# Gated DeltaNet heads: diagonal blocks folded before they are replicated, sums of squares as column tiles, a ring of masked blocks

## What was changed

Eight edits in `Delta` and `delta_stage`:
1. The diagonal blocks: DVE masks `wt` to them, sums over the eight blocks of a row (`tensor_reduce`), and SP writes the resulting 128 x 144 tile twice to DRAM, both directions; then it reads them replicated, with 16 as the slowest dimension instead of 8.
2. Sums of squares give 32 rows for each third of the columns, in one bank; root and reciprocal work on 96 x 384; `spread` (three products over 32 rows) brings the result back to 128 rows in PSUM.
3. Eight masked blocks are made before `substitute` of direction 1 (POOL), in two buffers and in the places of raw q and of v; after that five of them are a ring.
4. The last product of the finished output moves to POOL (`gated`), before `substitute`.
5. Convolution of v moves into the slots 0 to 6 of direction 1, its silu to slot 7.
6. `expand` of direction 1 moves to slot 5 and its turns to slots 6 to 8; `tt` of direction 1 shares a place with the output sum.
7. DVE convolves q at the head's start, around the keys' product; the queries' norm is one product behind `expand` of direction 0.
8. ACT splits panel 3 after the exponentials and the output's square instead of before; POOL splits panel 4 after `substitute`; silu and square of q stand before the copy of v.

```diff
-        self.t, self.tt = [t0, self.v_tok], [sb("tt0", [P, T]), self.raw["v"]]
+        self.t, self.tt = [t0, self.v_tok], [tt0, self.osum]
-        self.bm = [sb(f"bm{i}", [P, TW]) for i in range(2)]
+        self.bm = [sb(f"bm{i}", [P, TW])[:] for i in range(2)]
+        self.bm += [t[:, i * TW:(i + 1) * TW] for t in (self.raw["q"], self.vf) for i in range(3)]
...
+TURN = 6
+RING = 5
+def mask_buffer(n):
+    return n if n < RING + NB else (n - RING - NB) % RING
+def mask_before(n):
+    return n - (RING + NB if n < 2 * RING + NB else RING)
...
                 for d in range(2):
-                    sp.wait_ge(wt_ready, 2 * h + (d + 1))
-                    for b in range(NK):
-                        lines = slice(b * BASE, (b + 1) * BASE)
-                        sp.dma_start(s.blocks_dram[d, b].rearrange("n m c -> m n c"),
-                                     by_block(dn.wt[d])[lines, :, lines]).then_inc(a_out, 16)
-                    sp.wait_ge(a_out, 32 * NK * h + 16 * NK * (d + 1))
-                    sp.dma_start(dn.rep[d][:].rearrange("p n m c -> p (n m c)"),
-                                 s.blocks_dram[d].rearrange("b (o n) m c -> b o (n m c)", o=1
-                                                            ).to_broadcast([NK, BASE, NT * BASE * BASE])
+                    sp.wait_ge(wt_ready, 6 * h + 3 * (d + 1))
+                    copies = s.blocks_dram[d].rearrange("(b r) (m x) -> r b m x", r=2, m=BASE)
+                    for r in range(2):
+                        sp.dma_start(copies[r], dn.part[d][:].rearrange("p n c -> p (n c)")).then_inc(a_out[d], 16)
+                for d in range(2):
+                    sp.wait_ge(a_out[d], 32 * h + 32)
+                    sp.dma_start(dn.rep[d][:].rearrange("p m n c -> p (m n c)"),
+                                 s.blocks_dram[d].rearrange("b (o x) -> b o x", o=1
+                                                            ).to_broadcast([2 * NK, BASE // 2, NT * BASE * BASE])
                                  ).then_inc(rep_full[d], 16)
...
+                def gated(h):
+                    pool.wait_ge(post_step, 2 * h)
+                    mul(dn.osum[:], dn.osum[:], dn.silu_z[:]).then_inc(y_done, 1)
                 split(h, 3)
-                masked(0, 0)
-                masked(0, 1)
+                for c in range(RING + NB):
+                    masked(0, c)
+                if not first:
+                    gated(h)
+                substitute(pool, 1, h)
+                for c in range(RING + NB, SLOTS):
+                    masked(0, c)
                 split(h, 4)
-                substitute(pool, 1, h)
-                for c in range(2, SLOTS):
-                    masked(0, c)
...
-            def sums(g, t):
+            def sums(bank, t):
                 for i in range(TT):
-                    mm = pe.matmul(psum[:, 3 * g + i, 0:TW], s.ones[:], t[:, i * TW:(i + 1) * TW],
+                    mm = pe.matmul(psum[32 * i:32 * i + 32, bank, 0:TW], s.ones[:, 0:32], t[:, i * TW:(i + 1) * TW],
                                    start=True, stop=True)
+            def spread(t):
+                for i in range(TT):
+                    rows = slice(32 * i, 32 * i + 32)
+                    mm = pe.matmul(psum[:, 3 + i, 0:TW], dn.first[rows, :], t[rows, 0:TW], start=True, stop=True)
...
                 tile(2, 0)
-                pe.wait_ge(l2k_read, h + 1)
+                pe.wait_ge(recip, 2 * h + 1)
+                spread(dn.raw["v"]).then_inc(l2_full, 1)
+                if not first:
+                    pe.wait_ge(post_act, 2 * h - 1)
+                    sums(6, dn.osq).then_inc(post_full, 1)
+                tile(2, 1, 0, KC // 2)
                 pe.wait_ge(kn_ready, h + 1)
                 nine(1, lambda n: blk(dn.kn, n), lambda n: blk(dn.kn, n)).then_inc(grp_full, 1)
-                tile(2, 1)
+                tile(2, 1, KC // 2, KC)
                 tile(2, 2)
+                pe.wait_ge(sq_ready["q"], h + 1)
+                sums(7, dn.kd[0]).then_inc(l2_full, 1)
...
-                    if 4 <= c < 4 + NB:
-                        turn_of(1, c - 4)
+                    if TURN <= c < TURN + NB:
+                        turn_of(1, c - TURN)
...
-                split(h, 3)
                 for d in range(2):
                     act.wait_ge(dec_ready, 2 * h + (d + 1))
                     act.activation(dn.pt[d][:], dn.rows[d][:], ACT.Exp).then_inc(decay_act, 1)
                 if not first:
                     square_o(h)
+                split(h, 3)
...
+            def blocks_of(d, h):
+                dve.tensor_tensor(dn.wt[d][:], dn.wt[d][:], dn.pt[d][:], ALU.mult).then_inc(wt_ready, 1)
+                dve.tensor_tensor(dn.ub[d][:].rearrange("p (n w) -> p n w", w=P), by_block(dn.wt[d]),
+                                  mask(dn.diag[:], NT), ALU.mult).then_inc(wt_ready, 1)
+                dve.tensor_reduce(dn.part[d][:], dn.ub[d][:].rearrange("p (n b c) -> p n c b", b=NK, c=BASE),
+                                  AX.X, ALU.add).then_inc(wt_ready, 1)
...
+                recip_k(h + 1)
+                for m in range(2):
+                    conv("q", dn.qn, h + 1, h, m)
+                norm_k(h + 1)
+                if not first:
+                    recip_o(h)
+                for m in range(2, 7):
+                    conv("q", dn.qn, h + 1, h, m)
                 for d in range(2):
-                    dve.wait_ge(decay_act, 4 * h + (d + 3))
-                    dve.tensor_tensor(dn.wt[d][:], dn.wt[d][:], dn.pt[d][:], ALU.mult).then_inc(wt_ready, 1)
+                    blocks_of(d, h)
+                if not first:
+                    norm_o(h)
+                recip_q(h)
                 substitute(dve, 0, h)
                 expand(dve, 0, h)
+                norm_q(h)
...
-                        if d == 0 and c == 1:
-                            dve.wait_ge(conv_step["v"], 7 * h + 7)
+                        if d == 0 and c == TURN - 1:
+                            dve.wait_ge(y_stored, 16 * h + 16)
                             expand(dve, 1, h)
-                        if d == 0 and c in NORM_Q:
-                            norm_q(NORM_Q.index(c))
+                        if d == 1 and c < 7:
+                            conv("v", dn.vf, h + 1, h, c)
```

More of the change, by code:

```diff
@@ L1548, in __init__ @@
         self.unit = sb("unit_blocks", [P, BASE])
+        self.first = sb("first_of_rows", [P, P])
         self.low = sb("neg_masks", [P, 2, P], BF16)
@@ L1589, in _ @@
             sp.wait_ge(stored, 16)
-            for t, name in ((dn.level, "level"), (dn.low, "low"), (dn.diag, "diag"), (dn.unit, "unit"),
+            for t, name in ((dn.level, "level"), (dn.low, "low"), (dn.diag, "diag"), (dn.unit, "unit"), (dn.first, "first"),
                             (dn.conv, "conv_dn"), (dn.onorm, "onorm")):
@@ L2004, in _, with tile @@
             pe.wait_ge(sq_ready["k"], 1)
-            sums(1, dn.raw["v"]).then_inc(l2k_full, 1)
+            sums(3, dn.raw["v"]).then_inc(l2_full, 1)
             def body(h, first, more):
-                def tile(j, t):
+                def tile(j, t, k0=0, k1=KC):
                     buf = (p0 + j) % 2
-                    if t == 0:
+                    if t == k0 == 0:
                         pe.wait_ge(s.split_low.sem, 4 * h + (p0 + j + 1))
-                    for k in range(KC):
+                    for k in range(k0, k1):
                         mm = three_products(pe, psum[:, t, 0:TW], s.wh[buf][:, k * P:(k + 1) * P],
@@ L2076, in d_of @@
                         read(READ_Z)
+                        pe.wait_ge(qn_ready, h + 1)
                     if n >= 3:
@@ L2200, in square, with root @@
                 act.activation(sq[:], t[:], ACT.Square).then_inc(sq_ready[n], 1)
+            def root(to, bank, scale):
+                return act.activation(to[0:32 * TT, 0:TW], psum[0:32 * TT, bank, 0:TW], ACT.Sqrt, scale=float(scale),
+                                      bias=s.eps[0:32 * TT, 0:1])
             def norm_k(i):
-                act.wait_ge(l2k_full, i)
-                act.activation(tiled(dn.raw["v"][:]), banks(s, 1), ACT.Sqrt, scale=float(D), bias=s.eps[:, 0:1]
-                               ).then_inc(l2k_read, 1)
+                act.wait_ge(l2_full, 4 * i - 3)
+                root(dn.raw["v"], 3, D).then_inc(l2k_read, 1)
             def square_o(h):
@@ L2210, in square_o, with root_o @@
                 act.activation(dn.osq[:], dn.osum[:], ACT.Square).then_inc(post_act, 1)
-            def root_o(h):
-                act.wait_ge(post_full, h)
-                act.activation(tiled(dn.osq[:]), banks(s, 1), ACT.Sqrt, scale=float(D // P),
-                               bias=s.eps[:, 0:1]).then_inc(post_act, 1)
+            def root_o(h, bank):
+                act.wait_ge(post_full, 2 * h - 1)
+                root(dn.osq, bank, D // P).then_inc(post_act, 1)
             split(0, 1)
@@ L2265, in body @@
                 act.sem_inc(grp_read, 1)
```

(15 more changed lines are left out.)

157 lines of the change are left out of this document (83 added, 74 removed).

## What the kernel has to compute

```
q = l2norm(silu(conv(q))) * 128**-0.5;  k = l2norm(silu(conv(k)));  v = silu(conv(v))
a_mat = where(strict, beta * (k k^T) * decay, 0) + eye
u, w  = triangular_solve(a_mat, [v * beta, k * (beta * exp(gc))])
scan over chunks: v_new = u - w S;  o = qg S + (q k^T * decay) v_new;  S = S * g_last + kd^T v_new
out = rmsnorm(o_forward + o_backward) * silu(z)
```

## Where the time went without the edit

| | us |
|---|---|
| median of 3 runs | 4006.91 (4004.53 to 4014.75) |
| profiled execution, its own time | 4018.73 |
| its span, first to last instruction | 4017.0 |
| busy: PE / PEld / DVE / ACT / POOL | 3387.3 / 3249.3 / 1953.1 / 1046.4 / 1073.5 |

### Its profile

One profiled execution on the slowest core, in us unless ns is written; L12 is line 12 of the kernel. 1 busy time (PEld: TensorE's weight loads), 2 busy tenths in 40 slices (PEclk: granted clock), 3 DMA queues, 4 the chain that ended last, 5 costly groups with the idle time before them and its releaser, 6 DMA issues. The chain is left out here.

```text
span 4017.0 us, 52218 instructions
## 1 busy us (share of the span) xinstructions
PE 3387.3 (84%) x20166; PEld 3249.3 (81%) x20166; DVE 1953.1 (49%) x2815; ACT 1046.4 (26%) x1573; POOL 1073.5 (27%) x773
## 2 busy tenths in 40 slices
PE   3974898999999996776868668696779899999996
PEld 2961788999999996676868668586779799999996
DVE  8759545643343358435454554645554423222227
ACT  3235432211111112423333233433330311111110
POOL 2223002211221113252342434334251311111110
PEclk8996899999999998888989889898989999999998
DMA  4420101211211211312122121221312111111111
GB/s 166 176 81 5 55 17 68 79 64 64 80 65 62 80 68 63 83 25 55 36 44 56 38 63 24 55 44 41 62 49 90 37 43 43 40 45 43 38 43 69
DMA packets 119444, 236.85 MB, mean 59 GB/s; under 512 B 28189, under 2 KB 76989, under 8 KB 116285
## 3 DMA queue, kind: packets, MB, share of 16 engines
q1 hardware_dynamic: 119228, 233.58, 19.2%
HBM read 217.48 MB, written 16.08 MB: 58 GB/s over the span
## 5 line engine op out<-in xcount | busy, mean ns | idle before, releaser
L55 PE MATMUL psum<-h_high,panel_high 128*128 128x384 f32 x3624 | 1248.2, 344 | 114.8 <-DVE h_low L495 80.4
L57 PE MATMUL psum<-h_high,panel_low 128*128 128x384 f32 x3624 | 1222.5, 337 | 2.3 <-issue 2.3
L56 PE MATMUL psum<-h_low,panel_high 128*128 128x384 f32 x3624 | 1223.3, 338 | 0.0
L187 POOL TENSOR_TENSOR panel_low<-panel_raw,panel_high 128x1024 fp32r<-128x1024 f32 x196 | 487.0, 2485 | 1919.2 <-ACT panel_high L182 1876.2
L55 PEld LDWEIGHTS psum<-h_high,panel_high 128*128 128x128 f32 x3624 | 690.4, 191 | 144.5 <-issue 90.3
L56 PEld LDWEIGHTS psum<-h_low,panel_high 128*128 128x128 f32 x3624 | 691.1, 191 | 2.5
L57 PEld LDWEIGHTS psum<-h_high,panel_low 128*128 128x128 f32 x3624 | 689.6, 190 | 0.0
L847 DVE TENSOR_TENSOR ffn_product<-ffn_silu_gate,psum 128x1152 f32<-128x1152 f32 x44 | 59.6, 1354 | 715.9 <-PE psum L57 714.5
L55 PE MATMUL psum<-ffn_mid_high,panel_high 128*128 128x384 f32 x1056 | 355.1, 336 | 21.1 <-DVE ffn_product L847 12.3
L182 ACT ACTIVATE panel_high<-panel_raw 128x1024 fp32r<-128x1024 f32 x195 | 205.3, 1053 | 627.3 <-PE psum L57 560.2
L56 PE MATMUL psum<-ffn_mid_low,panel_high 128*128 128x384 f32 x1056 | 353.5, 335 | 0.0
(11 more groups left out here) (305 smaller groups left out, 4820.5 us busy)
## 6 DMA issues: line engine op xcount, KB each, us to landing
panel_raw<-in_stream SPq DMA_DIRECT2D x197, 512.0 KB, 3.3
ffn_mod_panels<-in_wmod SPq DMA_DIRECT2D x24, 1024.0 KB, 7.7
dn_rep<-blocks_spill SPq DMA_DIRECT2D x16, 1152.0 KB
in_mod_panels<-in_wmod SPq DMA_DIRECT2D x16, 1024.0 KB, 6.4
dn_qg<-rows_spill SPq DMA_DIRECT2D x16, 576.0 KB, 14.4
first_mod_panels<-in_wmod SPq DMA_DIRECT2D x8, 1024.0 KB, 13.9
x<-in_x SPq DMA_DIRECT2D x3, 1536.0 KB, 14.5
x<-in_x SPq DMA_DIRECT2D x1, 4608.0 KB, 15.0
```

Of the source, the lines that this page charges most:

```text
L55: pe.matmul(out, wh, xh, start=first, stop=False)
L56: pe.matmul(out, wh, xl, start=False, stop=False)
L57: return pe.matmul(out, wl, xh, start=False, stop=last)
L187: pool.tensor_tensor(self.wl[buf][:], self.raw[buf][:], self.wh[buf][:].bitcast(F32), ALU.subtract).then_inc(self.split_low.sem, 1)
```

## A guess before measuring

Each head was taken as one chain over PE, ACT, DVE, SP and POOL with gaps. Gains of 1.6 us to the first turn and 22.6 after made 24.2 a head, 194 for eight: 3813 us, range 3740 to 3880.

## Timing with the edit

New time over old: 0.9601, so faster.

Median 3848.48 us over 4 runs (3845.12 to 3856.41), against 4009.23 over 4 runs of the kernel before: ratio 0.9601, 95% interval 0.9580 to 0.9623. The forecast was 3813 us, so the gain came, but 160 us of it and not 194. The profiled execution has a span of 3843.3 us, 4017.0 before.

A forecast was written before the change was run, and what follows sets the result against it.

The forecast's parts named there:

- small reciprocals: Keys and output, before the first turn: reciprocals on 96 x 384 take 2.55 us instead of 7.35 at full width.
- The read: Replicated blocks before the first turn: 16 DMA engines instead of eight, 5.1 us instead of 10.1, landing 7.6 after issue.
- the panel's split: ACT's split of panel 3 comes 4.2 us later, so SP's states and dn_qg behind that panel's load go out 4.2 later.
- The waits on dn_kn, dn_t and dn_bm: PE's waits in the heads disappear: 4.24 us before the key products; dn_t and dn_bm together 23.2 us a head.
- The last convolution steps and the silu of v: End of direction 1: the silu in slot 7 behind the last convolution step costs the chain 2.6 us.
- the forecast's 1.2 for three copies: Chain: three copies before the first block, hidden until now, cost 1.2 us.
- 23.2 + 6.0: Chain gains a head: 23.2 us from the dn_t and dn_bm waits, 6.0 from the half clock that goes with them.
- the last rival: POOL's substitution becomes the gate at expand 1: 10 us a head slower, 4087 us; chance 0.05.
- The reduce: DVE's sum over the diagonal blocks in the fold, before the read, taken at 1.36 us.
- two subtractions of 0.55 and 1.36 to 2.12, 2.8 us: First turn of direction 1: expand comes right behind update 5 and the turn asks at once, 2.8 us lost.
- The 8.4 us of the old row: DVE's substitution between the read and expand of direction 0, taken at 8.4 us as in the old profile.
- The spreads: Three calls of three 384-column products on PE, taken at 2.2 us each, +6.5 us before the first turn.

The follow-up runs named there:

- interleave: The changed kernel with SP's order made spill 0, read 0, spill 1, read 1, dn_qg's loads still ahead; 3833.05 us, ratio 0.9556 to the kernel before.
- late_masks: The changed kernel with only two masked blocks of direction 0 made before POOL's substitution, the rest behind it; 3851.34 us, ratio 0.9616 to the kernel before.
- qg_late: The changed kernel with the two dn_qg loads moved in SP's order behind the store of y; 3845.05 us, ratio 0.9585 to the kernel before.
- expand3: The changed kernel with DVE's expansion of direction 1 behind update 3 instead of update 5; 3810.85 us, ratio 0.9494 to the kernel before.
- pool_after: The changed kernel with one more wait, so POOL's substitution starts when DVE's is done; 3834.78 us, ratio 0.9572 to the kernel before.

## Review

### Why the prediction was right, and where 34 us went

**Held.** The small reciprocals cost 2.54 to 2.55 us, as forecast. The read runs on all 16 engines, 7.5 us from issue to substitution against 7.6. dn_qg goes out 13.4 us into the head, 9.3 before: 4.1 later, where the panel's split was to cost 4.2. That SP writes both directions before it reads does not hold up the first read as long as dn_qg's data stands ahead: interleave shows it. The waits on dn_kn, dn_t and dn_bm are gone. The last convolution steps and the silu of v cost waits of 0.81 + 1.87 = 2.7 us at the last blocks, 2.6 forecast. With these 2.7, the 5.3 of the expansion (below) and the forecast's 1.2 for three copies put back, the chain gained 28.8 us where the prediction had 23.2 + 6.0. That the waits went is shown; which edit took each away is shown in part. For direction 0's blocks the prediction named those made ahead, and late_masks shows that the earlier end of POOL's work does without them. What took the dn_t and dn_kn waits away follows from the order of the work and was not tried alone. POOL's inverse is done at 57.8 us of the head, 11 us before it is asked for: the gate of the last rival is far away. The reduce takes 2.14 us, not 1.36, and that costs nothing here, since dn_qg's packets hold the read longer than the fold does: without them, in qg_late, the first turn comes 1.4 us earlier.

**Missed, in the chain: the expansion of direction 1.** The step "two subtractions of 0.55 and 1.36 to 2.12, 2.8 us" counted the wait and stopped there. The wait is 3.5 us in the mean, since the expansion runs beside POOL (2.07 in the third head, up to 3.45), and PE then works slowly; in late_masks, where it takes 1.75, the wait is the 2.8 of the forecast. expand3 prices the whole at 5.3. That is 2.5 of the 3.0 us by which the chain fell short. The same sentence that put 6.0 us on the half clock behind the old waits should have put some behind the new ones.

**Missed, ahead of the first turn: DVE's substitution.** The 8.4 us of the old row were kept, though a faster read brings POOL's data too, and so POOL's work beside DVE's. The row for it was there, POOL's 1.41 against 0.44, and I used it for POOL alone; POOL was hardly slowed (13.8 us against 14), DVE was, by 2.3. pool_after shows it. The total hid it: the read went out at 31.4 us of the head where I had 33.3, and 2.3 less 1.9 is most of the 0.7 us that the first turn came later than forecast. That the two nearly cancel was luck. The forecast's own times have POOL start at 2037.7, before DVE ends at 2041.0, so the overlap stood in the prediction and got no price.

**Without effect.** The spreads cost 0.9 and not 2.2, the sums 0.85; PE is at the first turn 3.2 us sooner than I had it (42.8 against 46.0), and its wait there is 8.3 and not 4.7. What PE saves ahead of a turn that DVE's chain sets comes out as waiting, and the wait costs clock.

The two misses are 2.5 and 2.3 us of a head; with the read's 1.9 back, 2.9 of the 3.8 us that a head fell short. The other 0.9 us was not traced; single heads lie between 149.6 and 154.6 us. 3.8 us times eight are 30 of the 35 us between forecast and median.

### What to carry to other kernels

When a transfer gets faster, list all who start on it: two engines that were kept apart by a slow read may now work at once and slow each other, and a wait that keeps them apart can pay (2.4 us of a head here). Price a new stall as the wait and the slow products behind it. Where a transfer has two holds, spill order and other packets in its queue, undo both before judging either: here 6 and 18 us alone, 59 together.

### What the runs showed of the hardware

Three products of 384 columns on a quarter of the columns (or rows) of PE, x6 records, take 0.85 (0.92) us, against 2.17 for three of full width. They run beside each other: in the trace three of the six records start within 0.02 us, at 1945.14, and each lasts 0.5. A substitution step of DVE on a tile of 63 elements goes from about 0.22 to 0.47 us beside POOL's. The time at the loop's way back does not shrink with the work in front of it: some 4.0 us from the start of the last products to the first of the next round, whether these take 0.85 us or 2.1.
